# Modulation products summed by VectorE during the feed-forward products, low parts of weights by GpSimd

## The edit

The last 88 modulation chunks are laid out anew: a section is four chunks, each with 512 columns for four of the eight row blocks. VectorE multiplies each row block by its element of silu(c), one scalar to a partition, and adds it to an accumulator of 128x512, for both streams: eight operations to a chunk. When a section's four chunks are summed, TensorE sums the four accumulators over the partitions with a matrix of ones (three side steps later), ScalarE copies the rows, and one step later TensorE turns them and VectorE adds the bias. Chunks are now taken after each inward product and after five of the eight outward products of a half, four in the projections of the even mixer, none in the scan. In feed-forward parts with 512 columns GpSimd makes the low parts of weights instead of VectorE. The eight accumulators lie where the scan has its tiles.

```diff
...
     def modulation(self, name, at, pair, dest, bias, sections):
-        self.side += [(name, at, sec, q, pair, dest, bias) for sec in sections for q in range(D // 256)]
+        self.side += [(name, (at + sec) * 4 + 2 * half + b, b, half, sec, pair, dest, bias) for sec in sections
+                      for half in range(2) for b in range(2)]
     def side_step(self, n=1):
         for _ in range(n):
+            self.move_sections()
             if not self.side:
                 return
-            name, first, sec, q, pair, dest, bias = self.side.pop(0)
-            i, landed, raw, _ = self.next_chunk(name, first + sec * 4 + q, CHUNK, parts=False)
-            bank, bank_freed = self.banks.take()
-            row, row_freed = self.temps.take()
-            self.add("mod_rows", i=i, landed=landed, w=raw.rearrange("p (k n) -> p k n", k=KD), pair=pair, bank=bank,
-                     bank_freed=bank_freed, row=row, row_freed=row_freed)
-            self.done_with(i, ("mod_rows", i))
-            self.banks.give(bank, ("mod_row", i))
-            self.end_side()
-            at = sec * KD + 2 * q
-            self.side_open = (i, row, dest[:, at:at + 2, :], self.vec(bias[0], bias[1] + at, 2))
-
-    def end_side(self):
-        if self.side_open is None:
-            return
-        i, row, out, bias = self.side_open
-        self.side_open = None
-        bank, freed = self.banks.take()
-        self.add("mod_turn", i=i, row=row, bank=bank, freed=freed, out=out, bias=bias)
-        self.temps.give(row, ("mod_turned", i))
-        self.banks.give(bank, ("mod_sum", i))
+            name, at, b, half, sec, pair, dest, bias = self.side.pop(0)
+            i, landed, raw, _ = self.next_chunk(name, at, CHUNK, parts=False)
+            before = None if half == 0 else self.opened[b][1]
+            if half == 0:
+                self.opened[b] = ([self.accs.take() for _ in range(2)], i)
+            self.add("mod_part", i=i, before=before, landed=landed, w=raw.rearrange("p (k n) -> p k n", k=4),
+                     c=[[self.mem["silu_c"][:, pair, 4 * half + k, s:s + 1] for s in range(2)] for k in range(4)],
+                     accs=self.opened[b][0])
+            self.done_with(i, ("mod_part", i, 3, 1))
+            if (b, half) == (1, 1):
+                self.sections.append(dict(id=i, age=0,
+                                          accs=self.opened[0][0] + self.opened[1][0], out=dest[:, sec * KD:(sec + 1) * KD, :],
+                                          bias=self.vec(bias[0], bias[1] + sec * KD, KD)))
+    def move_sections(self, every=False):
+        for x in list(self.sections):
+            x["age"] += 1
+            if x["age"] == 3 or every and x["age"] < 3:
+                bank, freed = self.banks.take()
+                x["row"], row_freed = self.temps.take()
+                self.last_total = x["id"]
+                self.add("mod_total", id=x["id"], bank=bank, freed=freed, accs=x["accs"], row=x["row"], row_freed=row_freed)
+                for acc, _ in x["accs"]:
+                    self.accs.give(acc, ("mod_total", x["id"]))
+                self.banks.give(bank, ("mod_row", x["id"]))
+            if x["age"] == 4 or every:
+                bank, freed = self.banks.take()
+                self.add("mod_turn", i=x["id"], row=x["row"], bank=bank, freed=freed, out=x["out"], bias=x["bias"], many=4)
+                self.temps.give(x["row"], ("mod_turned", x["id"]))
+                self.banks.give(bank, ("mods", x["id"]))
+                self.sections.remove(x)
     def finish_side(self):
         while self.side:
             self.side_step()
-        self.end_side()
+        self.move_sections(True)
+    def rows_now(self, at, dest, sec, q):
+        i, landed, raw, _ = self.next_chunk("ada_first", sec * 4 + q, CHUNK, parts=False)
+        bank, bank_freed = self.banks.take()
+        row, row_freed = self.temps.take()
+        self.add("mod_rows", i=i, landed=landed, w=raw.rearrange("p (k n) -> p k n", k=KD), pair=0, bank=bank,
+                 bank_freed=bank_freed, row=row, row_freed=row_freed)
+        self.done_with(i, ("mod_rows", i))
+        self.banks.give(bank, ("mod_row", i))
+        at = sec * KD + 2 * q
+        return i, row, dest[:, at:at + 2, :], self.vec("ada_b", at, 2)
+    def turn_rows(self, i, row, out, bias):
+        bank, freed = self.banks.take()
+        self.add("mod_turn", i=i, row=row, bank=bank, freed=freed, out=out, bias=bias, many=2)
+        self.temps.give(row, ("mod_turned", i))
+        self.banks.give(bank, ("mod_sum", i))
     def section(self, dest, sec, op, value):
         self.add("section", view=dest[:, sec * KD:(sec + 1) * KD, :], op=op, value=value)
...
             found = {}
-            self.side_step()
             self.project(w_in[0], w_in[1] + j, KD, 2 * P, n, lambda k: self.n_parts(k, n), ready,
                          lambda t, bank, m: found.__setitem__(t, (bank, m)))
+            self.side_step()
             gated(j, found)
...
                 for i, part in enumerate(parts):
-                    self.side_step()
                     at = w_out[1] + (half * (D // 256) + q) * 2 + i
                     banks = self.project(w_out[0], at, len(part), 256, n,
                                          lambda k: (a_hi[:, placed[part[k]][0], 0:n], a_lo[:, placed[part[k]][0], 0:n]),
                                          [placed[j][1] for j in part],
                                          lambda t, bank, m: finish(2 * q + t, bank, m, half == 1),
                                          first=i == 0, last=i == 1, banks=banks)
+                    if i == 0 or q == 0:
+                        self.side_step()
+                    else:
+                        self.move_sections()
+            last = ("product", max(i for i, x in enumerate(self.asked) if x[0] == w_out[0]), 1)
             for j in tiles:
-                self.a_free[placed[j][0]] = ("product", len(self.asked) - 1, 1)
+                self.a_free[placed[j][0]] = last
 
         half = KF // 2
+        self.low_on_pool = n == TOK
         if found is None:
-            self.side_step()
             found = [{}, {}]
             self.drain(self.first_inward(w_in, n, ready, found))
         for j in range(2):
...
+        self.low_on_pool = False
 
     def first_ffn(self, dest):
         n, per = TOK, D // 256
...
         def scale_shift(q):
-            self.side = [("ada", 0, sec, q, 0, dest, ("ada_b", 0)) for sec in (1, 0)]
-            self.finish_side()
+            rows = [self.rows_now(0, dest, 1, q)]
+            rows.append(self.rows_now(0, dest, 0, q))
+            for x in rows:
+                self.turn_rows(*x)
             self.add("section", view=dest[:, KD + 2 * q:KD + 2 * q + 2, :], op=ALU.add, value=1.0)
...
-        self.modulation("ada", 0, 0, dest, ("ada_b", 0), [2, 3, 4, 5, 6, 7, 8])
+        self.modulation("ada", -2, 0, dest, ("ada_b", 0), [2, 3, 4, 5, 6, 7, 8])

...
         for c in range(2):
             self.project("even_in", c, KD, 256, n, src, ready, conv(2 * c, q_t))
+            self.side_step()
...
         for c in range(2, 4):
             self.project("even_in", c, KD, 256, n, src, ready, conv(2 * c, k_t))
+            self.side_step()
         bank, freed = self.banks.take()
         self.add("decays", bank=bank, freed=freed, lf=lf, gates=gv, c_col=c_col)
         self.banks.give(bank, ("c_col",))
         self.split_kept = 1
         for c in range(2):
             self.project_tokens("even_in", 4 + c, KD, 256, range(TT), src_t, ready, store_pairs(v, c, ACT.Copy))
+        self.move_sections(True)
 
...
-        self.interleave([item(d, step) for step in range(TT) for d in range(2)], 2, 1, beside)
+        self.interleave([item(d, step) for step in range(TT) for d in range(2)], 2, beside)
+        self.accs.free = [(b, ("scan_h", 1, TT - 1)) for b, _ in self.accs.free]

...
-        self.modulation("ada", 36, 0, mods[1], ("ada_b", N_MOD * KD), [1, 0, 2, 3, 4, 5, 6, 7, 8])
+        self.modulation("ada", N_MOD - 2, 0, mods[1], ("ada_b", N_MOD * KD), [1, 0, 2, 3, 4, 5, 6, 7, 8])

...
-    def mod_turn(i, row, bank, freed, **_):
+    def mod_total(id, bank, freed, accs, **_):
+        pe.wait_ge(*at("mod_part", id, 3, 1))
+        pe.wait_ge(*at(*freed))
+        for g, (acc, _) in enumerate(accs):
+            m = mm(bank[32 * g:32 * g + 32, :], ones[:, 0:32], acc[:, :], True, True)
+        m.then_inc(*up("mod_total", id))
+
+    def mod_turn(i, row, bank, freed, many, **_):
-        for j in range(2):
+        for j in range(many):

...
+
+    def mod_total(id, bank, row, row_freed, **_):
+        act.wait_ge(*at("mod_total", id))
+        act.wait_ge(*at(*row_freed))
+        run(row[:, :], bank[:, :], ACT.Copy).then_inc(*up("mod_row", id))

...
-    def mod_turn(i, bank, out, bias, **_):
+    def mod_part(i, before, landed, w, c, accs):
+        dve.wait_ge(*at(*landed))
+        if before is None:
+            dve.wait_ge(*at("silu_c"))
```

(47 more changed lines are left out.)

## What the kernel has to compute

```python
def _modulation(s, w, b):                     # s: (B, 1024), w: (1024, 9 * 1024)
    m = s @ w + b
    return m.reshape(s.shape[0], N_MOD, 1, D_MODEL)
...
    for layer in range(DEPTH):                # 2
        mod = _modulation(sc, ada_w[layer], ada_b[layer])       # sc = silu(c)
        modc = _modulation(scc, ada_w[layer], ada_b[layer])     # scc = silu(c_ctx)
        h = h + 0.5 * mod[:, 2] * _swiglu(_modulate(h, mod[:, 0], mod[:, 1]), ffn_w_in[layer, 0], ffn_w_out[layer, 0])
        ...                                   # a mixer (a scan in layer 0, attention in layer 1)
        h = h + 0.5 * mod[:, 8] * _swiglu(_modulate(h, mod[:, 6], mod[:, 7]), ffn_w_in[layer, 1], ffn_w_out[layer, 1])
        ...                                   # the context stream hc likewise
```

## The kernel as it stood

| | before |
|---|---|
| time, median of 3 runs | 2616.8 us (2615.62 to 2617.86) |
| profiled execution | 2614.65 us, span 2612.9 us |
| TensorE matmul / weight load busy | 94% / 77% |
| VectorE, ScalarE, GpSimd busy | 45%, 38%, 9% |
| low part of a weight chunk, VectorE, mean of 204 | 2013 ns |
| low part of an activation tile, 128x512, VectorE, mean of 110 | 585 ns |
| mean granted TensorE clock | 0.969 of full speed |
| DMA | 336.62 MB, 129 GB/s over the span |

### Profiler output for the unedited kernel

How to read it: one execution, slowest core, us unless ns; L and a number is a source line. 1 busy time by engine, 2 the same in 40 slices (tenths; PEclk the granted TensorE clock), 3 DMA queues, 4 the chain that set the end, 5 groups by cost and what they waited for, 6 DMA issues and landing times.

```text
span 2612.9 us, 35357 instructions
## 1 busy us (share of the span) xinstructions
PE 2462.4 (94%) x14874; PEld 2005.4 (77%) x14874; DVE 1165.4 (45%) x1953; ACT 983.3 (38%) x1545; POOL 230.3 (9%) x83
## 2 busy tenths in 40 slices
PE   7999999998889999999999999989989977988997
PEld 4777777886657778877777877579978856777997
DVE  4323334345654323334323335835554486633654
ACT  4222223344233222223222223644444644654543
POOL 0000000001000000000000003020003562123000
PEclk9999999999989999999999999989999988998998
DMA  7435433223433453223445332024542201113452
GB/s 277 187 148 218 175 146 104 97 97 138 142 125 145 163 184 113 67 87 145 180 173 193 131 108 94 33 97 166 187 147 101 84 1 50 49 49 113 158 196 83
DMA packets 53071, 336.62 MB, mean 129 GB/s; under 512 B 5680, under 2 KB 7728, under 8 KB 21040
## 3 DMA queue, kind: packets, MB, share of 16 engines
q1 hardware_dynamic: 52912, 334.35, 35.8%
HBM read 333.28 MB, written 1.05 MB: 128 GB/s over the span
## 4 chain that ended last, share of the span: by engine, by line
PE 86%; DVE 7%; ACT 3%; issue 3%; DMA 0%; DVEq 0%; SPq 0%; POOL 0%; ACTq 0%
PE bank L1463 84%; PE bank L1472 2%; DVE temp L1979 1%; DVE column L2252 1%; ACT w_hi L1792 0%; DMA h<-tokens 0%; DVE temp L2268 0%; DVE l_q L2243 0%; DVE w_lo L1991 0%; DVE temp L2239 0%; ACT y_hi L1835 0%; ACT temp L1810 0%; DVE n_lo L2033 0%; DVE temp L2367 0%; ACT n_hi L1835 0%
## 5 line engine op out<-in xcount | busy, mean ns | idle before, releaser
L1463 PE MATMUL bank<-n_hi,w_hi 128*128 128x512 f32 (+1 forms) x2312 | 822.0, 356 | 36.6 <-DVE n_lo L2033 12.7
L1463 PE MATMUL bank<-n_hi,w_lo 128*128 128x512 f32 (+1 forms) x2312 | 810.6, 351 | 0.0
L1463 PE MATMUL bank<-n_lo,w_hi 128*128 128x512 f32 (+1 forms) x2312 | 810.4, 351 | 0.0
L1991 DVE TENSOR_TENSOR w_lo<-raw,w_hi 128x2048 fp32r<-128x2048 f32 (+2 forms) x204 | 410.3, 2013 | 660.7 <-ACT w_hi L1792 660.7
L1792 ACT ACTIVATE w_hi<-raw 128x2048 fp32r<-128x2048 f32 (+3 forms) x251 | 420.1, 1675 | 574.8 <-DMA raw<-ffn_in 253.3
L1463 PEld LDWEIGHTS bank<-n_hi,w_hi 128*128 128x128 f32 x2312 | 446.3, 193 | 101.6 <-issue 27.3
L1463 PEld LDWEIGHTS bank<-n_hi,w_lo 128*128 128x128 f32 x2312 | 445.5, 193 | 56.7
L1463 PEld LDWEIGHTS bank<-n_lo,w_hi 128*128 128x128 f32 x2312 | 446.5, 193 | 52.5
L2419 POOL TENSOR_TENSOR w_lo<-raw,w_hi 128x2048 fp32r<-128x2048 f32 (+2 forms) x47 | 182.7, 3890 | 2119.5 <-ACT w_hi L1792 2119.5
L1463 PE MATMUL bank<-a_hi,w_hi 128*128 128x512 f32 (+1 forms) x880 | 308.2, 350 | 0.0
L1463 PE MATMUL bank<-a_hi,w_lo 128*128 128x512 f32 (+1 forms) x880 | 305.3, 347 | 0.0
(11 more groups left out here) (334 smaller groups left out, 2453.3 us busy)
## 6 DMA issues: line engine op xcount, KB each, us to landing
raw<-ffn_in SPq DMA_DIRECT2D x88, 1024.0 KB, 6.9
raw<-ada SPq DMA_DIRECT2D x72, 1024.0 KB, 4.9
raw<-ffn_out SPq DMA_DIRECT2D x32, 768.0 KB, 5.2
raw<-mod SPq DMA_DIRECT2D x24, 1024.0 KB, 4.9
raw<-up SPq DMA_DIRECT2D x22, 1024.0 KB, 4.8
raw<-ffn_out SPq DMA_DIRECT2D x32, 640.0 KB, 4.4
raw<-even_in SPq DMA_DIRECT2D x12, 1024.0 KB, 5.0
raw<-mix_out SPq DMA_DIRECT2D x8, 1024.0 KB, 4.7
```

The costliest lines, as they stand in the source:

```text
L1463: return pe.e.matmul(out, lhs, rhs, start=start, stop=stop, skip_group_check=True)
L1991: tt_(out, raw, hi.bitcast(F32), ALU.subtract).then_inc(*up("w_lo", i))
```

## A guess before measuring

TensorE was taken to bound the feed-forward steps. Minus 96 us and 25 us back in the scan, against 48, about 13 and some 8 us, gave minus 52 us: 2565 us, range 2525 to 2612.

## Measured

Change in run time: +0.5%.

| | before | after |
|---|---|---|
| median | 2617.86 us (2615.62 to 2620.45, 5 runs) | 2630.28 us (2627.09 to 2636.99, 5 runs) |
| ratio, 95% interval | | 1.005 (1.0039 to 1.0062): slower, by about 0.5% |
| span of the profiled execution | 2612.9 us | 2635.2 us |

The profiled execution after the change is one of its longer ones, so its stages add up to 22.3 us more, not to the 12.4 us between the medians.

A forecast was written before the change was run, and what follows sets the result against it.

The forecast's parts named there:

- the two leftover chunks: After the second feed-forward half, ahead of the next norm: two times eight VectorE operations and the sum, about 13 us lost.
- Even at 9 to 10 us a step it should fit 10.9.: Feed-forward steps: VectorE, slowed beside GpSimd to 9 to 10 us a step, should still fit TensorE's 10.9 us of products.
- the strongest way to the other side: VectorE, slowed by GpSimd, becomes the limit; held raw slots delay weights 2 us in some 60 inward steps: about 2685 us.
- What leaves TensorE in the feed-forward parts: 68 chunks leave TensorE's path, minus 96 us; 22 sections' column sums and transposes, 2.2 us each, add 48 us.
- the 68 chunks: Of 96 modulation chunks, those counted in steps bound by TensorE; taking them off the path was to save 96 us.
- Scan and even mixer: 25 us back in the scan, where VectorE idled waiting for turns; some 8 us of new waits in the even mixer.

## Review

### Why the prediction was wrong

The forecast was 2565 us (2525 to 2612), faster; the kernel took 2630.28 us in place of 2617.86, slower by 0.4 to 0.6%.

**The main cause.** While GpSimd subtracts a weight chunk (4.6 us), a VectorE operation with both inputs in SBUF does not go on; VectorE's sums of the modulation and its low part of the gate are such operations. In two inward steps this added 6.9 us: eight sums took 9.73 us in place of 5.38, and one low part of the gate 3.26 in place of 0.69. So the raw slots (the four buffers into which all weights are loaded) came free late, the weights behind them were loaded late, and an inward step took 12.1 us, where the products alone take 10.9 and the step with the modulation product had taken 12.3. With GpSimd's subtraction cut to 64 of 2048 columns (the rest left out), everything else in place, a step took 10.9 us and the kernel 2583.26 us. That is 47 us of the 65 us between forecast and result. The rest lies mostly in the two leftover chunks and the scan, told below. That run also hands over the low parts of the weights some 4 us sooner; what this alone is worth beside the sums is not shown.

**The step that failed: "Even at 9 to 10 us a step it should fit 10.9."** The forecast took VectorE beside GpSimd for slower by a rate, from four subtractions with a mean of 1222 ns where 585 is the mean of such subtractions, and let VectorE's work of a step fit into TensorE's 10.9 us. The trace before shows what lay behind that mean (tile view, then timeline):

```profile
L2033 DVE TENSOR_TENSOR n_lo<-e_u,n_hi x4: 677/680/2848, 623.0 to 626.9; 128x512 fp32r<-128x512 f32 x4
...
623.00 2.86 POOL L2419 TENSOR_TENSOR w_lo<-raw,w_hi 128x1024 fp32r<-128x1024 f32 x1 [18.52 <-ACT w_hi L1792]
623.56 2.85 DVE L2033 TENSOR_TENSOR n_lo<-e_u,n_hi 128x512 fp32r<-128x512 f32 x1
```

Three of the four took 0.68 us; one took 2.85 and ended 0.55 us after GpSimd's subtraction. (The 585 ns is a mean over two widths; 512 columns alone take 692.) It was a stop: what is stopped is charged with what is left of GpSimd's operation, not with a share of its own. For the eight sums alone 9 to 10 us was even met, at 9.7, but VectorE's round has more in it, the gate's two operations (0.7 us each) and 0.8 us of waiting for ScalarE between them. Where this round alone set the step (weights split two places ahead) it took 11.7 us, and in the changed kernel the loop through the raw slots took 12.1.

The forecast named held raw slots as the strongest way to the other side and gave slower a chance of 0.12. The way was right and the price, 2 us late in each of some 60 inward steps, more than twice too high: in the profiled executions the three feed-forward parts took 54 us more than with GpSimd cut short, 0.8 us for each of their 66 inward steps. That was enough to use up what had been saved.

**What leaves TensorE in the feed-forward parts: right in size, partly by luck.** Forecast 96 us out, 48 us in for the sections' sums, net minus 48. The three parts took 1243.9 us before and 1192.3 us with GpSimd cut short: minus 51.6. With GpSimd's full operation they took 1246.1. Two terms behind the net were off. Only 64 of the 68 chunks lay in these parts; and a section (four chunks) cost TensorE 1.5 us for its column sum and its turns (transposes), not 2.2: with GpSimd cut short the products on either side of a sum start 1.32 us apart, and those on either side of the turns 0.59 us, where 0.23 us is the rule. At these prices the net for the 20 sections summed there would be an estimated minus 60 us; the 8 us between stay open.

**The two leftover chunks: right in kind, mis-sized.** Forecast 13 us, measured 28 (a stop of 36.0 us in place of 7.9). The forecast counted the sums and left out a load. VectorE does not go from one chunk's sums to the next; between them its order has the low part of a weight chunk that is loaded only when the first chunk's slot is free. The chain of waits after the change shows it:

```profile
1172.84 5.31 DVE acc L2036 x8
1178.17 4.78 DMA raw<-ffn_in
...
1184.91 4.21 DVE w_lo L2048
1189.12 5.31 DVE acc L2036 x8
```

TensorE waited 21.6 us for this, and its granted clock was lower behind it: 0.58 over the stop, where it was 1.00 before, and the same eight products of the norm took 1.88 us in place of 1.07. Taking the two chunks in the feed-forward part instead gave 2631.02 us: the stop fell to 8.5 us, that part grew by 13 us and the first one by 5.

**Scan and even mixer: near.** Forecast 25 us back in the scan and 8 us lost in the projections; measured 18.8 (140.9 to 122.1) and 10.7 (167.2 to 177.9).

**What was not the cause.** The longer way of the weights: the kernel before with GpSimd's low parts alone took 2616.62 us, no difference. VectorE's waits for the turns: with the bias added one step later they fell from 49.1 to 6.3 us and the kernel took 2636.87 us, no gain. The order of loads and splits alone: with the weights split two places ahead it took 2647.18 us, no gain either; the feed-forward parts gained about 6 us and the stop at the leftover chunks grew to 50. That order does make a loop, though: with VectorE making the low parts again, ahead of the sums in its order, a step took 17.0 us and the kernel 2945.82 us. So VectorE had free capacity in that run (2.3 + 5.4 + 1.4 us of work in a step), but not at the time when it was wanted.

### What to carry to other kernels

Before work goes to VectorE and GpSimd together, look in the trace for the maximum, not the mean, of VectorE operations with two SBUF inputs beside a GpSimd operation: if one lasts to GpSimd's end, count up to GpSimd's whole duration on top of VectorE's time. When an engine takes over a buffer's release, follow the buffer round: what its release loads, what stands behind that load in each engine's order, and whether the way back to the same engine is shorter than the steps it spans. Spare busy time on an engine is no room if its instructions stand behind ones that wait for it.

### What the runs showed of the hardware

The stop was the surprise. A sum of 744 ns became 5149 ns at most, and a subtraction of 0.69 us became 3.26 us and ended 0.54 us behind GpSimd's; the subtraction with one PSUM input kept its 0.69 us inside GpSimd's 4.61 us. The Trainium skill, "SBUF — State Buffer", section "Who interferes with whom", says that a VectorE instruction with two SBUF inputs contends with a GpSimd instruction that reads SBUF; its section "Summary: rules for kernel authors" adds that the second of the two to issue is blocked until the first has finished. This case's trace agrees: all 81 stretched operations (52 sums and 29 subtractions) ended 0.54 to 0.56 us after an operation of GpSimd, and eight sums of 5.38 us took 4.35 us more where one fell on them. GpSimd's operations grew longer in turn, though seldom: a low part of 1280 columns that began at 940.54 among VectorE's sums took 6.71 us, where the mean of this width is 2.94 with GpSimd's low parts put into the kernel before.
